# A state-space model's parameter chain moved from the heads' stage into the mixer, outer products shared with GpSimd, and attention's query halves made in two steps

## What was changed

The chain that turns the step sizes and eigenvalues into powers, rotation and coefficients is made in the mixer, in 18 pieces at slots of heads 1 to 4, and its results are kept in tiles that outlive the mixer. In the heads' stage only tables, scaled b, vectors, skip and outer products are left, at other slots; ScalarE has a schedule of its own; a slot's low weights come ahead of its pieces. GpSimd makes the outer products of powers 1 to 5 in a row once the parameters have landed, VectorE those of 8, 7 and 6. In attention the two halves of the next head's queries are made in the first and second steps of a head, and all three parts of the keys in the third. The pieces of the chain themselves are the same operations as before.

```diff
+    chain = [("step", 0), ("angles", 0), ("base", 0)] + [("power", k) for k in range(2, TAU + 1)]
+    chain += [("reverse", 0), ("turns", 0), ("rotation", 0), ("rotation", 1), ("rotation", 2), ("negate", 0),
+              ("coefficients", 0), ("coefficients", 1)]
+    free = [last["f", h] + d for h in range(1, 5) for d in (6, 10, 12, 16, 18, 20)]
+    for s, (name, k) in zip(free, chain):
+        at.setdefault(s, []).append(("param", name, k))
...
                 for s in range(END):
                     for piece, h, k_ in at.get(s, ()):
...
+
+                def param(name):
+                    if name == "step":
+                        act.wait_ge(steps_in, 48)
+                        act.activation(dt[:, :], dt[:, :], ACT.Exp).then_inc(dt_ready, 1)
+                    elif name == "base":
+                        act.wait_ge(angled, 1)
+                        act.activation(mag[:, :], x1[:, :], ACT.Exp).then_inc(mag_ready, 1)
+                        act.wait_ge(reduced, 1)
+                        act.activation(si[:, :], r[:, :], ACT.Sin).then_inc(sines, 1)
+                        act.activation(co[:, :], ab[:, :], ACT.Sin).then_inc(sines, 1)
+                    elif name == "reverse":
+                        act.wait_ge(powered, 1)
+                        for q_ in range(2):
+                            for j in range(TAU):
+                                act.activation(pwt[:, q_, :, j], pw[:, q_, TAU - 1 - j, :], ACT.Copy)
 
...
+
+                def param(name, k_):
+                    a1, b1 = pw[:, 0, 1, :], pw[:, 1, 1, :]
+                    if name == "angles":
+                        dve.wait_ge(dt_ready, 1)
+                        ch.do(tt(x1[:, :], lr[:, :], dt[:, :], ALU.mult))
+                        dve.sem_inc(angled, 1)
+                        ch.do(tt(th[:, :], li[:, :], dt[:, :], ALU.mult))
+
...
+                    elif name == "power":
...
@@ -548,7 +649,9 @@
                 dve.wait_ge(rms_rooted, 2 * len(mean_parts))
                 for s in range(END):
                     for piece, h, k_ in at.get(s, ()):
-                        if piece == "decay":
+                        if piece == "param":
+                            param(h, k_)
+                        elif piece == "decay":
                             if h == 0:
...
@@ -685,37 +788,30 @@
         k *= 2
 
...
 
 
     W, NP, NQ, RING = NM // 3, NPAIR, 8, 6
-    BIG, TURN = 1.5 * 2.0 ** 23, 6.2831848
-    NS = 3 * DT
+    NS, BIG = 3 * DT, 1.5 * 2.0 ** 23
     ca, pwt, b_re, b_im, skip_diag, rot, m8, w_re, w_im = keep
-    at = {}
-    for s, name, k in ((-8, "step", 0), (-7, "angles", 0), (-5, "base", 0), (-4, "power", 2), (-3, "power", 3),
-                       (-2, "power", 4), (-1, "power", 5), (-1, "power", 6), (-1, "power", 7), (-1, "power", 8),
-                       (1, "turns", 0), (2, "rotation", 0), (2, "reverse", 0), (3, "coefficients", 0), (4, "table", 0),
-                       (5, "negate", 0), (5, "scaled_b", 0), (6, "vectors", 0), (7, "table", 1), (8, "outer", 1),
-                       (9, "outer", 2), (11, "outer", 3), (12, "outer", 4), (14, "outer", 5), (15, "outer", 6),
-                       (17, "outer", 7), (19, "outer", 8), (20, "outer", 0), (21, "skip", 0)):
+    pw, x3, x4, turn = (params[n] for n in ("powers", "coef_re", "coef_im", "turn"))
+    at, at_act = {}, {}
+    for s, name, k in ((0, "table", 0), (3, "vectors", 0), (5, "table", 1), (8, "scaled_b", 0), (9, "skip", 0),
+                       (11, "outer", 8), (14, "outer", 7), (17, "outer", 6)):
         at.setdefault(s, []).append((name, k))
+    for s, name, k in ((2, "table", 0), (7, "table", 1), (9, "outer", 0)):
+        at_act.setdefault(s, []).append((name, k))
...
     with Phase(nc, "heads_out") as ph:
-        def small(n):
-            return ph.sb(n, (P, NP))
...
         out, side = ([ph.sb(f"{n}{j}", (P, NM)) for j in range(2)] for n in ("out", "side"))
         ring = [ph.sb(f"a{j}", (P, NM)) for j in range(2)] + out
-        lr, li, dt, th, kk, r, ab, co, si, mag, x1, x2, x3, x4 = (small(n) for n in (
-            "lr", "li", "dt", "th", "kk", "r", "ab", "co", "si", "mag", "x1", "x2", "x3", "x4"))
         br, bi, cr, ci = (ph.sb(n, (P, NP, SG)) for n in ("br", "bi", "cr", "ci"))
-        pw = ph.sb("powers", (P, 3, TAU + 1, NP))
...
-        turn = ph.sb("turn", (P, NP))
+        pool_t1, pool_t2 = (ph.sb(n, (P, NP, SG)) for n in ("pool_t1", "pool_t2"))
...
-        steps_of = ((dt, "log_dt"), (lr, "lam_re"), (li, "lam_im"))
         loads = ((br, "b_re"), (bi, "b_im"), (steps, "steps"), (cr, "c_re"), (ci, "c_im"), (skip, "ssm_d"))
+        wide = lambda v: v.unsqueeze(2).broadcast_to([P, NP, SG])
+
+        def outer(ch, tt, k, u, v):
+
+            re, im = wide(pw[:, 0, k, :]), wide(pw[:, 2, k, :])
+            ch.inc(tt(u, re, cr[:, :, :], ALU.mult))
+            ch.do(tt(v, im, ci[:, :, :], ALU.mult))
+            ch.do(tt(ca[:, :, 0, k, :], u, v, ALU.add))
+            ch.inc(tt(u, im, cr[:, :, :], ALU.mult))
+            ch.do(tt(v, re, ci[:, :, :], ALU.mult))
+            ch.do(tt(ca[:, :, 1, k, :], u, v, ALU.subtract))
+
         with nc.Block() as block:
             @block.sync
...
                 load(0)
-                for buf, n in steps_of:
-                    sp.dma_start(buf[:], t[n]).then_inc(steps_in, 16)
                 for m in range(4):
...
-                    for name, k in at.get(m - HH, ()):
+                for s in range(NS):
+                    n, b = divmod(s, 3)
+                    for name, k in at_act.get(s, ()):
                         piece(name, k)
-                for s in range(NS):
-                    for name, k in at.get(s, ()):
-                        piece(name, k)
-                    n, b = divmod(s, 3)
                     if b == 0:
                         act.wait_ge(side_landed[n % 2], 16 * (n // 2 + 1))
                         act.activation(side[n % 2][:, :], side[n % 2][:, :], ACT.Sigmoid).then_inc(gated, 1)
...
@@ -858,15 +944,17 @@
 
             @block.gpsimd
             def _(pool):
+                ch = Chain(pool, pool_step)
                 pool.memset(quarter[:, :], float(np.pi / 2)).then_inc(quartered, 1)
+                pool.wait_ge(params_in, 16 * len(loads))
+                for k in range(1, 6):
+                    outer(ch, pool.tensor_tensor, k, pool_t1[:, :, :], pool_t2[:, :, :])
 
...
                              bi[:, :, :], t1[:, :, :], t2[:, :, :])
-                    elif name == "negate":
-                        ch.do(ts(pw[:, 2, :, :], pw[:, 1, :, :], -1.0, None, ALU.mult))
                     elif name == "outer" and k:
-                        re, im = wide(pw[:, 0, k, :]), wide(pw[:, 2, k, :])
-                        ch.inc(tt(t1[:, :, :], re, cr[:, :, :], ALU.mult))
-                        ch.do(tt(t2[:, :, :], im, ci[:, :, :], ALU.mult))
-                        ch.do(tt(ca[:, :, 0, k, :], t1[:, :, :], t2[:, :, :], ALU.add))
-                        ch.inc(tt(t1[:, :, :], im, cr[:, :, :], ALU.mult))
-                        ch.do(tt(t2[:, :, :], re, ci[:, :, :], ALU.mult))
-                        ch.do(tt(ca[:, :, 1, k, :], t1[:, :, :], t2[:, :, :], ALU.subtract))
+                        outer(ch, tt, k, t1[:, :, :], t2[:, :, :])
                     elif name == "skip":
                         for q in range(2):
                             rows = slice(32 * q, 32 * q + 32)
...
                        ALU.subtract).then_inc(x_low, 1)
-                    for name, k in at.get(m - HH, ()):
-                        piece(name, k)
                 for s in range(NS):
+                    n, b = divmod(s, 3)
                     if s == 1:
                         low(2)
+                    if n >= 2 and b == 1 and n + 1 < DT:
+                        low(n + 1)
                     for name, k in at.get(s, ()):
                         piece(name, k)
-                    n, b = divmod(s, 3)
-                    if n >= 2 and b == 1 and n + 1 < DT:
-                        low(n + 1)
                     if b == 0:
                         dve.wait_ge(gated, n + 1)
                         if n >= 2:
...
@@ -2420,7 +2438,7 @@
         h, j = divmod(s, 4)
         if s < 0 or h + 1 >= NH:
             return ()
-        return ((("q", h + 1, 0), ("q", h + 1, 1)), (("k", h + 1, 0), ("k", h + 1, 1)), (("k", h + 1, 2),), ())[j]
+        return ((("q", h + 1, 0),), (("q", h + 1, 1),), (("k", h + 1, 0), ("k", h + 1, 1), ("k", h + 1, 2)), ())[j]
 
     def turned_at(s):
         return tuple(("t", s - 1, i) for i in range(5)) if 1 <= s <= NS else ()
...
@@ -3014,18 +3032,22 @@
     mod2 = mods[:, 3 * DT:, :]
     vectors = {"residual": root.sb("residual_scale", (P, DT)), "operand": root.sb("operand_scale", (P, DT)),
                "ends": root.sb("norm_ends", (P, DT, 4))}
-    with Phase(nc, "mix") as outer:
-        rms = outer.sb("inverse_rms", (P, T1))
-        xa = pair(outer, "z", DT, T1)
```

(130 more changed lines are left out.)

20 lines of the change are left out of this document (2 added, 18 removed).

## What the kernel has to compute

```python
def s5_mixer(u, lam_re, lam_im, log_dt, b_re, b_im, c_re, c_im, d_skip, w_glu):
    ...
    dt = jnp.exp(log_dt.astype(jnp.float32))[:, None]
    mag = jnp.exp(lr * dt)
    ab_re = mag * jnp.cos(li * dt)
    ab_im = mag * jnp.sin(li * dt)
    den = lr * lr + li * li
    nr = ab_re - 1.0
    coef_re = (nr * lr + ab_im * li) / den
    coef_im = (ab_im * lr - nr * li) / den
    bb_re = coef_re[..., None] * br - coef_im[..., None] * bi
    bb_im = coef_re[..., None] * bi + coef_im[..., None] * br
    ...   # v = u * bb; s_t = ab * s_(t-1) + v_t over the sequence; y = c * s + d * u
    y = jax.nn.gelu(y.reshape(bsz, L, SSM_WIDTH)).astype(u.dtype)
    return y * jax.nn.sigmoid(y @ w_glu)

def first_block(x, ...):
    ...
    z = rmsnorm(h, mix_norm_g[l])
    p = z @ w_in[l]
    y_a = s5_mixer(p[..., :o1], ...)
    y_b = hgrn2_mixer(p[..., o1:o2], p[..., o2:o3], p[..., o3:o4], p[..., o4:o5], ...)
    merged = (jax.nn.sigmoid(p[..., o5:o6]) * (y_a @ w_ssm_proj[l])
              + jax.nn.sigmoid(p[..., o6:]) * (y_b @ w_hgrn_proj[l]))
    h = h + merged @ w_out[l]
    ...   # gated feed-forward; then a second block of pooling, Fourier mixing and attention

def _block_attention(q, k, v):
    ...   # 8 heads, 1024 queries in blocks, 1280 keys
    s = jnp.einsum('bqhd,bkhd->bhqk', qi, k, preferred_element_type=jnp.float32) * scale
    p = jax.nn.softmax(s, axis=-1).astype(v.dtype)
    return jnp.einsum('bhqk,bkhd->bqhd', p, v)
```

## Baseline

| what | value |
|---|---|
| median of three runs | 3454.78 us (3453.41 to 3455.07) |
| the profiled execution, its own time | 3446.28 us |
| span of its trace | 3444.5 us |
| TensorE busy, granted clock over the span | 92%, 0.952 |
| VectorE, ScalarE, GpSimd busy | 58%, 27%, 7% |
| mixer's first product group (L427), TensorE idle before it | 15.2 us, of it 10.3 us ended by the low weights of L521 |
| heads' stage, first and last matmul | 826.8 and 937.0 us |
| heads' stage, last three evictions (L997) | at 929.91, 933.64 and 937.42 us |
| issue of each of the three parameter loads before the operand (L748) | 0.42 to 0.43 us |
| the parameter chain on VectorE in the heads' stage, from its timeline | angles 2.5, seven powers 1.1 each, turns 1.5, rotation 4.4, coefficients 2.7 us |

### Profiler output for the unedited kernel

The page is one execution under the profiler, slowest core; times in us unless marked ns, Lnnn a source line. Parts: engine busy times, 40 slices in busy tenths (PEclk is TensorE's granted clock), DMA queues, the critical chain, the costliest instruction groups (busy, mean ns, idle before and its releaser), DMA issues. The chain is left out here.

```text
span 3444.5 us, 47716 instructions
## 1 busy us (share of the span) xinstructions
PE 3168.6 (92%) x20182; PEld 2925.0 (85%) x20182; DVE 1987.2 (58%) x2796; ACT 923.7 (27%) x1301; POOL 224.8 (7%) x226
## 2 busy tenths in 40 slices
PE   7999999998786999999999999999898977998787
PEld 7999999997765999999999999899898964555465
DVE  6665666665885655574465377444545526666446
ACT  5222222222331411211111111221323224444323
POOL 0000000000044000000000000000031001222200
PEclk9999999998878999999999999999999988999998
DMA  4223323233452443212212313211121330000132
GB/s 137 89 91 105 95 83 98 84 93 132 122 56 40 164 133 133 74 51 97 98 50 80 104 47 126 72 41 45 55 70 55 137 127 0 1 1 1 50 114 71
DMA packets 100669, 277.35 MB, mean 81 GB/s; under 512 B 13412, under 2 KB 32356, under 8 KB 100200
## 3 DMA queue, kind: packets, MB, share of 16 engines
q1 hardware_dynamic: 100456, 274.30, 24.9%
HBM read 214.60 MB, written 59.65 MB: 80 GB/s over the span
## 5 line engine op out<-in xcount | busy, mean ns | idle before, releaser
L427 PE MATMUL mixer_in_dense<-mix_z_high,mixer_in_whigh 128*128 128x348 f32 x1312 | 431.4, 329 | 15.2 <-DVE mixer_in_wlow L521 10.3
L427 PE MATMUL mixer_in_dense<-mix_z_high,mixer_in_wlow 128*128 128x348 f32 x1312 | 427.2, 326 | 0.0
L427 PE MATMUL mixer_in_dense<-mix_z_low,mixer_in_whigh 128*128 128x348 f32 x1312 | 426.2, 325 | 0.0
L1412 PE MATMUL flow_dense<-rst_norms_operand_b_high,flow_whigh 128*128 128x342 f32 x1248 | 399.2, 320 | 0.4 <-DVE flow_wlow L1505 0.4
L1412 PE MATMUL flow_dense<-irst_norms_operand_b_low,flow_whigh 128*128 128x342 f32 x1248 | 398.3, 319 | 0.0
L1412 PE MATMUL flow_dense<-rst_norms_operand_b_high,flow_wlow 128*128 128x342 f32 x1248 | 397.5, 318 | 0.0
L1975 PE MATMUL joint_dense<-rst_norms_operand_b_high,joint_whigh 128*128 128x342 f32 (+2 forms) x1056 | 344.6, 326 | 18.5 <-DVEq L2092 10.1
L1975 PE MATMUL joint_dense<-rst_norms_operand_b_high,joint_wlow 128*128 128x342 f32 (+2 forms) x1056 | 341.4, 323 | 0.0
L1975 PE MATMUL joint_dense<-irst_norms_operand_b_low,joint_whigh 128*128 128x342 f32 (+2 forms) x1056 | 340.5, 322 | 0.0
L1412 PE MATMUL flow_dense<-first_operand_a_high,flow_whigh 128*128 128x342 f32 (+1 forms) x912 | 291.8, 320 | 16.8 <-DVEq L1526 16.8
L1412 PE MATMUL flow_dense<-first_operand_a_low,flow_whigh 128*128 128x342 f32 (+1 forms) x912 | 292.2, 320 | 0.0
(11 more groups left out here) (572 smaller groups left out, 5969.4 us busy)
## 6 DMA issues: line engine op xcount, KB each, us to landing
mixer_in_wstage<-w_in SPq DMA_DIRECT2D x56, 512.0 KB, 4.6
mixer_in_mod_w<-w_mod SPq DMA_DIRECT2D x64, 384.0 KB, 3.6
first_norms_weights<-w_up SPq DMA_DIRECT2D x44, 512.0 KB, 3.4
flow_side<-h SPq DMA_DIRECT2D x24, 512.0 KB, 5.0
h<-flow_out SPq DMA_DIRECT2D x24, 512.0 KB, 3.5
first_norms_weights<-ab_w_in SPq DMA_DIRECT2D x20, 512.0 KB, 3.5
p<-mixer_in_out SPq DMA_DIRECT2D x16, 528.0 KB, 2.9
first_norms_weights<-w_down SPq DMA_DIRECT2D x16, 512.0 KB, 3.5
```

Of the source, the lines that this page charges most:

```text
L427: mm = pe.matmul(bank(s)[:, 0:W], a[n % 2][:, P * m:P * (m + 1)], z[x][:, m, W * b:W * (b + 1)], start=m == 0 and i == 0, stop=m == DT - 1 ...
L1412: mm = pe.matmul(o, w[n % NW][:, P * k:P * (k + 1)], x[h][:, k, where], start=k == 0 and e == 0, stop=k == kt - 1 and e == 2)
```

## A guess before measuring

TensorE's matmul stream was taken to wait for VectorE in two of three stages. Terms of -14.2 - 1.3 - 1.3 + 1 - 5, about -21 us, gave 3434 us, range 3422 to 3447.

## Measured

About level: a run takes 0.40% less time than it did.

| | time, median | ratio to before, 95% interval |
|---|---|---|
| kernel before | 3454.78 us | 1 |
| changed kernel | 3438.6 us | 0.9960 (0.9946 to 0.9973) |

The change makes the kernel about 14 us faster by the ratio (9 to 19), 16 by the medians. The two profiled executions differ by only 4 us in span (3444.5 and 3440.5), because the one of before ran 8.5 us under its median and the one of the changed kernel 3.9 us over its own. Executions of one kernel spread by up to 21 us here (3432.5 to 3453.3 for the changed kernel with attention's order of before, with the granted clock of the whole between 0.948 and 0.955), so the profiles are compared stage by stage.

What follows compares the result with a forecast made beforehand.

Steps and rivals of the forecast that it cites:

- the sum of -21 us: Whole kernel: -14.2 - 1.3 - 1.3 + 1 - 5 us over heads' stage, loads, mixer and attention, about -21 us.
- Attention: Attention: splitting the query halves fills part of another step's wait, estimated 0.7 us for each of seven heads, 5 us gained.
- I take the whole gap, 14.2 us, and an estimated 1.3 us for the slow matmuls after it: Heads' stage: TensorE's wait before the fourth block goes entirely, 14.2 us, plus 1.3 us from slow matmuls behind it.
- VectorE's about 8 us for a block of weights: Heads' stage: VectorE needs about 8 us of the 11.4 us in which TensorE runs one block.
- whether GpSimd ends in time: Heads' stage: GpSimd's thirty outer-product operations, about 1.7 us each, end after 51 us, well ahead of the last matmul.
- The case in which the two engines work beside each other: Heads' stage: GpSimd over 3.5 us each beside VectorE; with mixer and attention costing some 10 us each, 3465 us; slower 0.04.
- The slow matmuls: Heads' stage, after the fourth block's wait: an estimated 1.3 us gained; the first of these matmuls took 0.66 us.
- The loads: Ahead of the heads' stage's first operand: three parameter loads, 0.43 us of issue each, worth 1.3 us gained.
- The mixer: Mixer: the chain, some 20 us on VectorE in 18 pieces, lands in slots without other new work; 1 us charged.

## Looking back

### Why the prediction held its range and still missed a step

The time fell from 3454.8 to 3438.6 us (ratio 0.9960); 3434 us was forecast, between 3422 and 3447. The direction is right and the time lies in the range, but the sum of -21 us was made of terms of which two were mis-sized, in opposite directions: the heads' stage was taken 11 us too high, attention 3 to 4 us too low. That the total came out within 5 us of the forecast is in part luck.

**The main cause of the outcome.** Two gains add up. Attention's split halves are worth about 8 us: with attention's new order as the only change the kernel took 0.9977 of the time before. The heads' stage with its start is worth about 6.6 us: with the whole change but for attention's order it took 0.9981. The heads' stage would have given some 8 us more if GpSimd's products had not held up VectorE: with all eight products on VectorE the stage lasts 97.6 us in place of 105.9, and the kernel takes 0.9930 of the time before.

**The step that failed: "I take the whole gap, 14.2 us, and an estimated 1.3 us for the slow matmuls after it".** The claim was that VectorE, with the chain gone, makes each block's low weights in time, so that TensorE never waits for them again. The 14.17 us wait for the fourth block did go, but TensorE waited 0.88 us there, 3.94 us for the fifth block, where it had not waited, and 2.88 us for the third, where it had waited 1.13 us. Its waits fell only from 15.3 to 7.7 us, and its busy time in the stage rose from 95.2 to 98.2 us. So the stage shortened by 4.6 us, where 15.5 were forecast. VectorE's about 8 us for a block of weights hold only while GpSimd is idle. With GpSimd beside it the 512-element products of scaled b took up to 1.68 us in place of 0.69, and the fifth block's low weights began 13.4 us after the first of those products in place of 7.7. Taking GpSimd's products out, or giving them to VectorE at later slots, removes the second and third wait and leaves one of 2.7 and 2.8 us.

**GpSimd was looked at in the wrong place.** The prediction asked whether GpSimd ends in time, at 1.7 us an operation, and it did: thirty operations took 46.1 us and ended at 893.1 us, 44 us ahead of the last matmul. The case in which the two engines work beside each other was only priced as a slower GpSimd, not as a slower VectorE. The Trainium skill, "SBUF — State Buffer", section "SBUF: two separate sides", has the rule: of a VectorE instruction with two inputs in SBUF and a GpSimd instruction that reads SBUF, the one that starts first holds the ports that the two engines share for the whole instruction, and "the other fully blocks". The same page of the Trainium skill, section "Who interferes with whom", adds that one input in SBUF, outside the 2-port modes (a faster way of working of some VectorE instructions), does not contend. The traces agree: products of two SBUF tensors go from 0.69 to as much as 1.68 us, a delay of about one GpSimd operation (1.06 us beside an idle VectorE), and evictions, whose other input is in PSUM, stay at 0.50 to 0.52 us.

**The first of the new waits has another cause.** It stays at 2.73 and 2.80 us without GpSimd's products. The timeline of ScalarE in the changed kernel shows what stands ahead of the third block's high weights:

```profile
850.35 1.09 ACT L893 ACTIVATE ssm_w_re<-heads_out_angle 128x1056 f32<-128x1056 f32 x1 [2.69 <-DVEq L981]
851.45 1.28 ACT L894 ACT_TABLE_LOAD   x1
...
854.92 1.28 ACT L915 ACT_TABLE_LOAD   x1
856.21 1.06 ACT L915 ACTIVATE heads_out_side<-heads_out_side 128x1026 f32<-128x1026 f32 x1
857.18 1.04 ACT L886 ACTIVATE heads_out_whigh<-heads_out_wstage 128x1024 fp32r<-128x1024 f32 x1
```

ScalarE's schedule puts the scan's first table, with a load of a function table in it and another one behind it for the gate, ahead of the copy that VectorE's low block needs. ScalarE began that table only after 2.69 us of waiting for VectorE's part of it, and VectorE's part had waited until 845.48 us for the last of the parameter loads. The prediction read VectorE's order and not ScalarE's. That moving the table behind the copy shortens this wait is argued from these rows; it was not tried, and 1.13 us of it were there before the change.

**The slow matmuls.** 1.3 us was to be won behind the long wait, where the granted clock had been 0.91 between 879 and 900 us. Instead TensorE's busy time rose by 3.0 us, with the clock down in two places, 0.88 between 857 and 871 us and 0.79 between 884 and 900 us, around the waits of 2.88 and 3.94 us. In two other traces with the new stage and the same three waits the busy time rose less, to 96.6 and 97.4 us; with the later waits gone it is 94.6 and 94.8 us, and the granted clock is 1.00 from 860 us to the stage's end.

**The loads** ahead of the first operand: 1.3 us forecast. The gap between the mixer's last and the stage's first matmul went from 13.5 to 12.3 us, so this term was right.

**The mixer**: 1 us was charged. No price shows: leaving the chain out of the mixer made the kernel no faster (0.9967 against 0.9960), and mixers with the chain lasted 796.5 to 808.8 us against 803.1 to 806.6 without it, at clocks of 0.97 to 0.99. The 5.7 us by which the changed kernel's mixer is longer in its profile belong to that execution's clock, since TensorE is not busy for 19.0 to 20.4 us in the mixers of all seven traces, and a comparison of two single profiles would have blamed the chain.

**Attention**: 0.7 us for each of seven heads was forecast; it is about 1.3 us, (361.8 - 352.4) / 7, and about 8 us of kernel time. The first step of a head loses 3.9 us, the second gains back 2.2 and the third 0.8, as forecast in kind: VectorE's idle time in a head's four steps falls from 16.4 to 14.5 us, so part of the second half's work does fill waits. What the prediction did not count is TensorE's clock. Before, the second step of every head ran at a granted clock of 0.80 to 0.86, behind a wait of TensorE in the first, and three of the seven fourth steps at 0.80 to 0.86; now five of the seven second steps and all the fourth ones run at 1.00. The fourth step, 0.6 us shorter without being touched, shows it best: its three slow cases took 8.0 to 8.5 us and now take 7.1, which is 3.6 of the 9.4 us; in one of them matmuls of the scores took 0.63 us in place of 0.40, and the next maximum waited 1.90 us for them. TensorE's busy time in attention fell by 11.5 us while its waits did not fall. How the rest of the gain divides between the filled waits and the clock was not separated.

### What to carry to other kernels

When work moves from VectorE to GpSimd, ask first what VectorE does in the same stretch and from where it reads, and only then whether GpSimd ends in time: VectorE's two-input operations on SBUF must be priced as stretched, evictions from PSUM need not be. A queue of work on an engine off the path costs nothing only if it doesn't slow the engine that is on it; here the same work was free on VectorE at slots with room. A wait that is taken away must also be looked for at the next blocks, and on every engine in the chain: here ScalarE's order stands behind the third block's wait, as its rows suggest. When two single profiles differ in a long stage that waits for nothing more than before, look at the granted clock of several executions before putting the difference down to the change; and when the clock differs in the same steps in every trace, as in attention here, it is part of the change.

### What the runs showed of the hardware that was not expected

How strongly the small operations suffer: vectors of eight elements for each partition, 0.16 to 0.18 us before, took 0.95 to 1.14 us in several cases beside GpSimd, about the length of one GpSimd operation of 512 elements (1.06 us when VectorE was idle). One of them before:

```profile
872.57 0.17 DVE L882 TENSOR_TENSOR all_norm_ends<-all_norm_ends,all_modulations 128x8 f32<-128x8 f32 x1
```

and in the changed kernel:

```profile
861.77 1.14 DVE L970 TENSOR_TENSOR all_norm_ends<-all_norm_ends,all_modulations 128x8 f32<-128x8 f32 x1
```

Not only operations with two inputs suffer: a TENSOR_SCALAR of 1056 elements on one SBUF tensor took 0.71 us before and 1.45 us beside GpSimd; whether it ran in a 2-port mode no row shows. It goes both ways: GpSimd's product at 872.31 us lasted 2.15 us, while VectorE's low block of 1.23 us, which began in the same moment, was not delayed.
